# Staggered weight units, an earlier read of the modulation, and wider spaced raw units in a two-layer diffusion backbone

## The diff under test

Three edits. `columns` can take its units "apart": the steps (tile kt, unit i) are sorted by kt + 2.5 i, so that the first unit runs tiles 0, 1 and 2, then the two units alternate, and the second unit ends alone with tiles 5, 6 and 7; each unit is waited for only at its own first step. This order is used for the pair at the start of layer 0's convolution and for the pair at the start of the shared expert. In layer 0's convolution, VectorE reads the turned modulation of the chunk before ahead of the splits and the conv arithmetic of columns 2 and 3, and no longer after them. The last four raw units stand behind units 25, 27, 29 and 30 of the shared expert, no longer behind 25, 26, 27 and 28; the other 24 stay.

```diff
--- before.py
+++ after.py
@@ -40,7 +40,7 @@
 ADA_BOTH = [(0, 10), (0, 11), (1, 0), (1, 1), (1, 2), (1, 3)]
 ADA_LAT = [(1, cc) for cc in range(4, 12)]
 RAW_AFTER = {2 * i + 1: (*ADA_BOTH[i // 2], i % 2) for i in range(12)}
-RAW_AFTER.update({2 * i + 2 if i < 12 else 13 + i: (*ADA_LAT[i // 2], i % 2) for i in range(16)})
+RAW_AFTER.update({f: (*ADA_LAT[i // 2], i % 2) for i, f in enumerate((*range(2, 26, 2), 25, 27, 29, 30))})
 SUM_AFTER = {f + 2: (l, cc) for f, (l, cc, part) in RAW_AFTER.items() if part}
 LAT_STEPS = {0: [2, 3, 0, 1], 1: [3, 2, 1, 0]}
 
@@ -1044,8 +1044,11 @@
                     split_to(POS[f"conv{l}", c] + 2)
                     if c < CT:
                         dve.wait_ge(*t.full(f"conv {l} {c} 0"))
-                        if l == 0 and c in ADA_LATER:
-                            split_to(POS[f"conv{l}", c] + 3)
+                        if l == 0:
+                            for cc in ADA_LATER.get(c - 1, []):
+                                modulation(0, cc, f"turn {cc}")
+                            if c in ADA_LATER:
+                                split_to(POS[f"conv{l}", c] + 3)
                         ps = bank_of(f"conv {l} {c} 0")
                         dve.wait_ge(*t.read(f"conv {l} {c} 1"))
                         TTn(yprod[:, 0:W], ps[:, 0:W], hh[:, c % 2, 0:W], ALU.mult).then_inc(
@@ -1069,7 +1072,7 @@
                             ps = bank_of(name)
                             TTn(conv[:, ch, 0:W], conv[:, ch, 0:W], ps[:, 0:W], ALU.mult).then_inc(read_of(name), 1)
                     if l == 0:
-                        for cc in ADA_LATER.get(c - 1, []):
+                        for cc in ADA_LATER.get(c - 1, []) if c >= CT else []:
                             modulation(0, cc, f"turn {cc}")
                         for cc in ADA_LATER.get(c, []):
                             split_to(POS["ada", 0, cc, 1] + 2)
@@ -1512,27 +1515,34 @@
                         spread_rstd(NT)
             turn_rows(3, ADA_FIRST[3])
 
-            def columns(units, width, kts, names, hi, lo, before=None, last_kt=KT - 1, js=(0, 1)):
-
-
-
-
-                for i, u in enumerate(units):
-                    sl = arrived(u)
+            def columns(units, width, kts, names, hi, lo, before=None, last_kt=KT - 1, js=(0, 1), apart=False):
+
+
+
+
+
+                steps = [(kt, i) for kt in kts for i in range(len(units))]
+                if apart:
+                    steps = sorted(steps, key=lambda s: s[0] + 2.5 * s[1])
+                begun, seen = set(), set()
+                for kt, i in steps:
+                    u = units[i]
+                    if i not in begun:
+                        begun.add(i)
+                        arrived(u)
+                        for j in js:
+                            if 0 in kts:
+                                pe.wait_ge(*t.free(names[i][j]))
+                    if before and kt not in seen:
+                        seen.add(kt)
+                        before(kt)
+                    sl = u % SLOTS
                     for j in js:
-                        if 0 in kts:
-                            pe.wait_ge(*t.free(names[i][j]))
-                for kt in kts:
-                    if before:
-                        before(kt)
-                    for i, u in enumerate(units):
-                        sl = u % SLOTS
-                        for j in js:
-                            w = slice(kt * 256 + j * P, kt * 256 + j * P + P)
-                            last = mm3(bank_of(names[i][j])[:, 0:width], whi[sl][:, w], wlo[sl][:, w],
-                                       hi[:, kt, 0:width], lo[:, kt, 0:width], kt == 0, kt == last_kt)
-                        if kt == last_kt:
-                            last.then_inc(unit_used, 1)
+                        w = slice(kt * 256 + j * P, kt * 256 + j * P + P)
+                        last = mm3(bank_of(names[i][j])[:, 0:width], whi[sl][:, w], wlo[sl][:, w],
+                                   hi[:, kt, 0:width], lo[:, kt, 0:width], kt == 0, kt == last_kt)
+                    if kt == last_kt:
+                        last.then_inc(unit_used, 1)
 
             for l in range(DEPTH):
                 W = NT if l == 0 else SEQ
@@ -1546,7 +1556,7 @@
                 u = [POS[f"conv{l}", c] for c in range(6)]
                 names = [[f"conv {l} {c} {j}" for j in range(2)] for c in range(6)]
                 n_rows = len(ADA_FIRST)
-                columns(u[0:2], W, range(KT), names[0:2], u_hi, u_lo, u_part)
+                columns(u[0:2], W, range(KT), names[0:2], u_hi, u_lo, u_part, apart=l == 0)
                 for c in range(1, 6):
                     if c >= 2:
                         columns(u[c:c + 1], W, range(KT), names[c:c + 1], u_hi, u_lo)
@@ -1761,7 +1771,8 @@
                         nf, at = GROUPS[g], POS["ffn", n]
                         names = [[f"ffn {g} {c + i} {j}" for j in range(2)] for i in range(2)]
                         if n == 0:
-                            columns([at, POS["ffn", 1]], NT, range(KT), names, u_hi, u_lo, u_ready)
+                            columns([at, POS["ffn", 1]], NT, range(KT), names, u_hi, u_lo, u_ready,
+                                    apart=True)
                         elif 1 < n and c < nf:
                             columns([at], NT, range(KT), names[0:1], u_hi, u_lo)
                         elif c >= nf:
```

## The program it belongs to

```python
def short_conv_mixer(u, w_cols, cw, rows):
    gb, gc, hh = jnp.split(u @ w_cols, 3, axis=-1)
    y = conv3(gc * hh, cw)                 # along grid rows of 64 for the latents
    return gb * y

def swiglu(u, w1, w3, w2):
    return (jax.nn.silu(u @ w1) * (u @ w3)) @ w2

for layer in range(2):
    mod   = silu(c) @ w_ada[layer] + b_ada[layer]        # shift, scale, gate, twice
    mod_c = silu(c_ctx) @ w_ada[layer] + b_ada[layer]
    u  = modulate(rmsnorm(h, norm1_g[layer]), sh1, sc1)  # uc from hc with mod_c
    y  = concat[short_conv_mixer(u, w_in[:, :1536]), mlstm(u, uc, w_in[:, 1536:])]
    h  = h + g1 * (y @ w_out[layer])
    u2 = modulate(rmsnorm(h, norm2_g[layer]), sh2, sc2)
    h  = h + g2 * (swiglu(u2) if layer == 0 else moe_swiglu(u2))   # top 2 of 8 experts
    ...                                    # layer 0: the same for the context hc
return rmsnorm(h, final_norm_g)
```

## Baseline

| what | before |
|---|---|
| median of three runs | 1836.34 us |
| profiled execution: its own time, its span | 1836.7 us, 1834.9 us |
| TensorE matmul busy | 1725.9 us (94%) |
| VectorE busy | 1334.0 us (73%) |
| ScalarE busy | 973.1 us (53%) |
| chain that ended last: TensorE, VectorE, DMA | 69%, 10%, 10% |
| TensorE at full clock, 85 to 95 us | 46 matmuls in 10.00 us |
| split on ScalarE, on VectorE, of one half unit | 1057 ns, 1222 ns |

### Its profile

How to read it: one execution, slowest core, us unless ns; L and a number is a source line. 1 busy time by engine, 2 the same in 40 slices (tenths; PEclk the granted TensorE clock), 3 DMA queues, 4 the chain that set the end, 5 groups by cost and what they waited for, 6 DMA issues and landing times.

```text
span 1834.9 us, 25782 instructions
## 1 busy us (share of the span) xinstructions
PE 1725.9 (94%) x8576; PEld 1417.1 (77%) x8576; DVE 1334.0 (73%) x1825; ACT 973.1 (53%) x1240; POOL 15.0 (1%) x20
## 2 busy tenths in 40 slices
PE   6689998989999998999887999999999999999997
PEld 3456887878888887888777887888878888878876
DVE  3566457567666653476465998999888989889987
ACT  4343235332222222352354777777777787777775
POOL 0000000000000000000100000000000000000000
PEclk7799999989999999989997999999999999999998
DMA  6356220326555553342230998989899999999995
GB/s 268 115 174 212 95 70 1 115 83 205 183 177 180 185 180 117 113 138 92 69 104 28 342 357 314 369 316 369 310 346 327 352 355 336 356 312 363 316 339 196
DMA packets 111231, 407.43 MB, mean 222 GB/s; under 512 B 12353, under 2 KB 12353, under 8 KB 111041
## 3 DMA queue, kind: packets, MB, share of 16 engines
q1 hardware_dynamic: 111168, 406.59, 63.1%
HBM read 405.49 MB, written 1.05 MB: 222 GB/s over the span
## 4 chain that ended last, share of the span: by engine, by line
PE 69%; DVE 10%; DMA 10%; issue 5%; ACT 5%; DVEq 1%; ACTq 0%; SPq 0%; POOL 0%
PE bank L1433 20%; PE bank L1435 19%; PE bank L1434 19%; DMA raw<-stream 10%; DVE wlo L908 6%; ACT whi L624 3%; PE bank L1834 2%; PE bank L1451 2%; PE bank L1478 1%; DVE h L1361 1%; PE bank L1500 1%; PE bank L1565 1%; PE bank L1922 1%; PE bank L1699 1%; ACT L624 0%
## 5 line engine op out<-in xcount | busy, mean ns | idle before, releaser
L624 ACT ACTIVATE whi<-raw 128x1024 fp32r<-128x1024 f32 x712 | 735.2, 1057 | 463.9 <-PE bank L1435 273.7
L908 DVE TENSOR_TENSOR wlo<-raw,whi 128x1024 fp32r<-128x1024 f32 x712 | 846.5, 1222 | 146.9 <-ACT whi L624 132.5
L1433 PE MATMUL bank<-whi,xe_hi 128*128 128x512 f32 (+1 forms) x768 | 294.3, 383 | 8.0 <-DVE wlo L908 8.0
L1433 PE MATMUL bank<-u_hi,whi 128*128 128x512 f32 (+1 forms) x672 | 253.2, 377 | 39.1 <-DVE wlo L908 19.1
L1435 PE MATMUL bank<-whi,xe_lo 128*128 128x512 f32 (+1 forms) x768 | 287.5, 374 | 0.0
L1434 PE MATMUL bank<-wlo,xe_hi 128*128 128x512 f32 (+1 forms) x768 | 286.5, 373 | 0.0
L1434 PE MATMUL bank<-u_lo,whi 128*128 128x512 f32 (+1 forms) x672 | 250.0, 372 | 0.0
L1435 PE MATMUL bank<-u_hi,wlo 128*128 128x512 f32 (+1 forms) x672 | 249.8, 372 | 0.0
L1433 PEld LDWEIGHTS bank<-u_hi,whi 128*128 128x128 f32 x672 | 131.1, 195 | 63.5 <-DVE wlo L908 26.1
L1433 PEld LDWEIGHTS bank<-whi,xe_hi 128*128 128x128 f32 x768 | 144.7, 188 | 43.3 <-DVE wlo L908 19.5
L1435 PEld LDWEIGHTS bank<-whi,xe_lo 128*128 128x128 f32 x768 | 144.4, 188 | 27.4
(11 more groups left out here) (229 smaller groups left out, 1934.7 us busy)
## 6 DMA issues: line engine op xcount, KB each, us to landing
raw<-stream SPq DMA_DIRECT2D x768, 512.0 KB, 5.7
h<-tokens SPq DMA_DIRECT2D x1, 2048.0 KB, 13.8
out<-result SPq DMA_DIRECT2D x2, 512.0 KB, 2.6
par<-params SPq DMA_DIRECT2D x1, 721.5 KB, 4.1
```

The source lines that it names most:

```text
L624: nc.scalar.activation(whi[n % SLOTS][:, c], raw[n % SLOTS][:, c], ACT.Copy).then_inc(hi_ready, 1)
L908: TTn(wlo[n % SLOTS][:, c], raw[n % SLOTS][:, c], whi[n % SLOTS][:, c].bitcast(f32), ALU.subtract).then_inc(lo_ready, 1)
L1433: mm(dst, a_hi, b_hi, start=start, stop=False)
```

## Expected

Where the change acts, TensorE was taken to set the pace. Gains of 5.7, 2.5, 5.2 and 2.2 us sum to 15.6 us, or 1820.7 us; with 1.3 us given back, 1822 us was predicted, between 1817 and 1829.

## On the chip

Change in run time: -0.65%.

The changed kernel takes 0.9935 of the time before, with a 95% interval of 0.9914 to 0.9955: medians of 20 runs each of 1828.01 us (1819.44 to 1844.23) and 1841.72 us (1826.30 to 1849.37). At 1841.72 us the ratio is 12.0 us, between 8.3 and 15.8; the two medians themselves lie 13.7 us apart.

A forecast was written before the change was run, and what follows sets the result against it.

The forecast's parts named there:

- the raw units: Shared expert's last raw units: moving them inside a stretch where TensorE has no idle time was to change nothing.
- The start of the convolution: Layer 0's opening pair: TensorE starts once the first unit is split, not both; gain 5.7 us.
- the seam behind the two: Behind the convolution's opening pair, TensorE idle 3.12 us: the first unit ends three tiles early, 2.6 us; gain 2.5 us.
- The early read of the modulation: Layer 0's convolution: the read moves ahead of about 3 us of conv arithmetic, removing two waits; gain 5.2 us.
- The expert's pair: Pair opening the shared expert: 2.6 us of lead covers the 2.26 us idle seam; gain 2.2 us, its start nothing.
- all later seams: Seams later in the kernel: 1.3 us of the summed gain was allowed to be given back there.
- The feared way to the other side: Convolution: half clock through the pair and a split held up by the modulation's wait, about 1842 us; slower given 0.04.

## Review

### Why the prediction was right in the causes of its gains and wrong about the raw units

The change made the kernel faster because it removed stops of TensorE at the start of layer 0's convolution and of the shared expert, which put it 19.8 us ahead by the shared expert's last group (0.5 us of that came before any edit); it gave 8.7 us back in this group, where the respaced raw units made new stops. The change as a whole measured 12.0 us (ratio 0.9935, 0.9914 to 0.9955). With the four raw units put back where they were and the rest of the change kept, the ratio is 0.9899; with the raw units respaced and nothing else, the kernel is slower, 1.0065 (1.0037 to 1.0093).

**The start of the convolution was right.** The forecast was 5.7 us, as TensorE starts once the first of the two opening units is split, and 2.5 us at the seam behind the two, 8.2 in all. TensorE started at 64.31 instead of 70.74 us (6.0 us earlier, counted from the norm ahead of the convolution), its two waits at the seam (1.88 and 1.19 us) shrank to one of 0.73 us, and the stage became 8.0 us shorter. Between two kernels that differ in this stagger alone it is 7.2 us (31.93 against 39.13 us).

**The early read of the modulation was right in its mechanism and sized too small.** The forecast was the 5.2 us of the two waits of TensorE for a bank that VectorE had still to read; the stage became 7.3 us shorter, both in the whole change and with the read and the expert's stagger alone. The waits were priced without the clock behind them: the granted clock was 0.97 and 0.95 in the 20 us windows from 120 and from 140 us, and 1.00 in both after the change. That is 1.6 us (0.03 and 0.05 of 20 us): behind the second stop eight matmuls start 0.43 us apart (slow matmuls, in what follows), where the others start 0.23 us apart. With 5.2 us it gives 6.8 of the 7.3 us. The granted clock takes two levels, 1.2 and 2.4 GHz, and a mean of 0.95 is time spent at the lower. The Trainium skill, "TensorE: Matmul & The Clock Gate", Part 1, says that "the default state is throttled, and activity releases the throttle"; by that rule a stop may cost more than its idle time, and the convolution's windows here agree, 0.95 against 1.00.

**The expert's pair was sized small for the same reason.** The forecast was 2.2 us for the seam behind the pair and nothing for its start. At the seam TensorE was idle for 2.26 us, and seven slow matmuls behind that cost 1.4 us more, 3.7 in all. Both are gone, since the next unit's split now begins at 383.05 us, 21.8 us after the first tile of `u`, and no longer 24.2 us after it (377.19 to 401.42 us). The span from the norm to the expert's last group became 4.2 us shorter with the whole change, 3.6 with the raw units put back and 2.6 with the read and this stagger alone. These three differ at the start of the pair, where 6, 8 and 13 matmuls were slow (5 before the change): up to 1.4 us between them, which has nothing to do with the seam. By this count the three would be 3.5, 3.1 and 2.1 us; the 0.5 to 0.7 us above it are not traced.

**The step that failed is the raw units.** The prediction moved the last raw units at a price of "nothing", because TensorE had no idle time in their stretch. The stretch is not free of stops. Before the change TensorE waits 5.5 us for the modulation ahead of 701.87 us, inside the last group; the waits had been read up to 620 us only, and a window from 680 to 700 us with 16.37 us of work in 20 was passed over. After the change there are three such waits, of 2.99, 3.77 and 3.70 us, 10.5 in all, and the group takes 128.3 instead of 119.6 us. Of the 8.7 us, 5.0 are these waits and 3.7 are longer busy time of TensorE (116.16 against 112.47 us for the same 537 recorded matmuls): 22 of them are slow, not 7, which at 0.2 us each is 3.0 us. Of the 22, 15 stand right behind the first two stops; the other 7, from 755 us on, follow a run of small matmuls. The mechanism is one of order: VectorE reads the summed modulation behind the split of the unit two steps on, and with the new spacing that unit's slot is held until TensorE ends the step it is in. With only this read moved ahead of the split, and the spacing kept, the waits vanish, no matmul of the group is slow, the group takes 112.6 us, and the kernel runs at 0.9861 of the time before (0.9803 to 0.9918). That the group was slower merely because TensorE reached it earlier is ruled out: with the raw units put back it was reached at 638.9 us and took 121.3 us with the one old wait, and with the raw units alone respaced it was reached at 660.9 us and took 131.3 us, with the same three waits.

**That the sum came out close is luck: two errors met.** Forecast were 14.3 us, measured 12.0 (8.3 to 15.8). The gains ahead of the last group were 4.2 us larger than the 15.6 forecast (19.8), and the last group took back 8.7 us where 1.3 were allowed for all later seams. The time itself, 1822 us, lies under the median of 1828.01 us, mostly because the 1836.34 us it started from, the median of three runs, lies 5.4 us under the 1841.72 us of twenty.

The feared way to the other side, a start that stays at the low clock and a read that holds up the split behind it, did not come about in the convolution: TensorE was back at a start every 0.23 us 4.4 us after its first matmul (64.31 to 68.73 us), and the read at 105.13 us waited for TensorE only until 0.6 us before the split could begin. In the shared expert it is the reverse order, a read held up by a split, that cost the time.

### What to carry to other kernels

Where one engine both frees a bank for TensorE and prepares later weights, put the short read that frees the bank ahead of the preparation: a read of 0.16 us behind a split that waits for a slot cost three stops of 3 to 3.8 us here. Before moving units in a stream through a fixed number of slots, work out for every later unit whose slot it inherits, and whether anything that TensorE needs soon stands in order behind that unit. Offset side-by-side units, so that TensorE starts on the first while the second is still being prepared, and the first frees its slot early; here the two together were worth 7 to 8 us at the convolution's start. Price a short stop above its idle time: one of 2.26 us came to 3.7 us here, though not every stop had slow matmuls behind it.

### What the runs showed of the hardware that was not expected

The same code took different times at the same place. From the first norm to the norm ahead of the shared expert the changed kernel took 281.8 us (76.52 to 358.31) and the one with the raw units put back, which is the same up to there, 278.4 us (77.03 to 355.41). The first has 21 slow matmuls in this span (starts 0.43 us apart, not 0.23), the second none; at 0.2 us each this is 4.2 us, enough for the 3.4 us between them. Their granted clocks differ, as TensorE's windows show for the first and the second (us, PE busy, PEclk, DMA share, GB/s):

```profile
160.00:180.00 20.00, 20.00 (x91) 0.91 0.58 204
...
300.00:320.00 20.00, 18.49 (x77) 0.83 0.32 106
```

```profile
160.00:180.00 20.00, 20.00 (x98) 1.00 0.60 208
...
300.00:320.00 20.00, 18.72 (x89) 1.00 0.32 106
```

In the first of these windows both kept TensorE busy throughout, yet one was granted 0.91 and recorded 91 matmuls where the other has 98. No stop stands ahead of the slow ones there, which begin at 167.74 us: ahead of them stand 16 matmuls of two columns (164.82 to 166.70 us), which count as busy time. The other trace has the same 16 and no slow one behind them. In the second window the slow matmuls stand behind stops of 1.95, 1.30 and 1.85 us (294 to 302 us) that the other trace has as well, again with no slow one behind them. So a short stop, or a run of small matmuls, does not always cost clock: behind stops of 1.9 to 5.5 us these traces have from none to 13 slow matmuls, up to 2.6 us. The Trainium skill, "TensorE: Matmul & The Clock Gate", Part 1, notes that the number of slow matmuls at the start of one kernel varies from run to run; these two traces agree with it in the middle of a kernel, 21 against none. A gain of that size is read from several traces, or from one stage, not from one total.
